# Recurrent branch of a hybrid trunk: the next tile's convolution between two scans, one decay square on ScalarE, one modulation row copied ahead of the roots

## What was changed

The convolution of tile i+1 is issued between the two directions' scans of tile i, and for i = 1 and 2 one weight split (`early_lo_part`) goes with it. The square of the second direction's decay moves from VectorE to ScalarE, behind its decay tanh and behind the first direction's scaled input (`s_rm`), as both use tile Q. ScalarE now takes the first latent half of x1 and copies modulation row 2 before the roots of tile 0. TensorE computes all of `z_unit(1, 0)` before the second group of eight transposes, which then run in one go.

```diff
             z_unit(0, 0)
-            z_unit(1, 0, range(0, 4))
+            z_unit(1, 0)
             pe.wait_ge(s_xs, 8)
-            for n in range(KD, KD + 4):
-                turn_in(n)
-            z_unit(1, 0, range(4, KD))
-            for n in range(KD + 4, 2 * KD):
+            for n in range(KD, 2 * KD):
                 turn_in(n)
             z_unit(0, 1)
...
-                    A_(AA[d][:], RH[d][:], ACT.Exp, ...)
+                    ins = A_(AA[d][:], RH[d][:], ACT.Exp, ...)
+                    if d:
+                        ins.then_inc(s_ra, 1)
                     A_(RH[d][:], RH[d][:], ACT.Tanh, ...).then_inc(s_ra, 1)
+                act.wait_ge(s_ra, 4 * i + 2)
+                act.wait_ge(s_rm, 2 * i + 1)
+                A_(Q[:], AA[1][:], ACT.Square).then_inc(s_ra, 1)
...
             take_x(1, ("c",))
-            rec_root(0)
             take_x(1, (0,))
             mod_row(2)
+            rec_root(0)
             take_x(1, (1,))
...
                 for d in range(2):
-                    dve.wait_ge(s_ra, 2 * i + d + 1)
+                    dve.wait_ge(s_ra, 4 * i + 2 * d + 1)
                     stt(out=IH[d][:], in0=IH[d][:], scalar=1.0, in1=U[i % 2][:], op0=ALU.add, op1=ALU.mult)
                     if d:
-                        dve.wait_ge(s_rm, 2 * i + 1)
-                    link(tt(Q[:], AA[d][:], AA[d][:], ALU.mult))
+                        dve.wait_ge(s_ra, 4 * i + 4)
+                    else:
+                        link(tt(Q[:], AA[0][:], AA[0][:], ALU.mult))
                     stt(out=RH[d][:], in0=Q[:], scalar=1.0, in1=RH[d][:], op0=ALU.add, op1=ALU.mult).then_inc(s_rm, 1)
...
-            def rec_scan(i):
-                for d in range(2):
+            def rec_scan(i, parts):
+                for d in parts:
...
+                if 1 not in parts:
+                    return
...
+            conv(0)
             for i in range(NI):
-                conv(i)
                 if i == 1:
                     for what, a in SPLIT[0:7]:
                         early_lo_part(what, a)
-                elif i > 1:
-                    early_lo_part("z", 2 * i + 4)
                 gelu_poly(i)
...
-                rec_scan(i)
+                rec_scan(i, (0,))
+                if i < NI - 1:
+                    conv(i + 1)
+                if 1 <= i < NI - 1:
+                    early_lo_part("z", 2 * i + 6)
+                rec_scan(i, (1,))
```

## What the kernel has to compute

```python
def rglru_direction(u, wa, ba, wx, bx, lam, h0, reverse):
    r = sigmoid(einsum(u, wa) + ba)
    ig = sigmoid(einsum(u, wx) + bx)
    log_a = -LRU_C * r * softplus(-lam)
    a = exp(log_a)
    b = sqrt(-expm1(2.0 * log_a)) * (ig * u)
    a_cum, b_cum = lax.associative_scan(_linear_combine, (a, b), axis=1, reverse=reverse)
    return b_cum + a_cum * h0[:, None, :]

def token_mixer(h, ...):
    z = h @ w_in                       # split in z_x, z_g, z_p, z_f
    hf, hb = recurrent_branch(z_x, ...)   # 4-tap convolution, then both directions
    y_a = (hf + hb) * gelu(z_g)
    y_p = pool_branch(z_p, ...)
    y_f = fourier_branch(z_f, ...)
    return concatenate([y_a, y_p, y_f]) @ w_out

mod = silu(c) @ mod_w + mod_b          # six rows of 1024
hx = rms_norm(x, norm_mix_g) * (1 + mod[1]) + mod[0]
x = x + mod[2] * token_mixer(hx, ...)
x = x + mod[5] * hier_moe(modulate(rms_norm(x, norm_ffn_g), mod[3], mod[4]), ...)
return rms_norm(x, final_norm_g)
```

## The kernel as it stood

| | before |
|---|---|
| time, median of 3 | 896.38 us (895.96 to 897.86) |
| profiled execution, its own time | 897.66 us |
| span of the profile | 895.9 us |
| TensorE busy | 797.0 us (89%) |
| VectorE busy | 615.8 us (69%) |
| ScalarE busy | 435.1 us (49%) |
| GpSimd busy | 193.8 us (22%) |
| mean granted TensorE clock | 0.949 |

### Its profile

The page is one execution under the profiler, slowest core; times in us unless marked ns, Lnnn a source line. Parts: engine busy times, 40 slices in busy tenths (PEclk is TensorE's granted clock), DMA queues, the critical chain, the costliest instruction groups (busy, mean ns, idle before and its releaser), DMA issues.

```text
span 895.9 us, 12282 instructions
## 1 busy us (share of the span) xinstructions
PE 797.0 (89%) x3985; PEld 594.7 (66%) x3986; DVE 615.8 (69%) x705; ACT 435.1 (49%) x539; POOL 193.8 (22%) x192
## 2 busy tenths in 40 slices
PE   2989998997989999995479998999999999899970
PEld 1555443475756778874468887888878888788860
DVE  2230589887868864546877895588965889646865
ACT  3232166484756622234246663366653677334553
POOL 1007993000000000000302133121431216332110
PEclk9899999998989999998689999999999999999985
DMA  9955744200200826226676996959979699946776
GB/s 357 342 137 183 239 141 142 94 24 24 93 2 24 323 76 235 110 100 220 225 256 214 345 375 222 313 179 348 375 213 328 194 368 378 367 121 222 265 229 244
DMA packets 85180, 193.65 MB, mean 216 GB/s; under 512 B 10644, under 2 KB 23074, under 8 KB 85150
## 3 DMA queue, kind: packets, MB, share of 16 engines
q1 hardware_dynamic: 77730, 167.51, 51.6%
q0 software_dynamic: 7056, 25.15, 11.3%
q10 hardware_dynamic: 364, 0.60, 0.2%
HBM read 169.12 MB, written 24.66 MB: 216 GB/s over the span
## 4 chain that ended last, share of the span: by engine, by line
PE 48%; DVE 15%; DMA 12%; POOL 10%; issue 7%; ACT 5%; DVEq 1%; POOLq 1%; SPq 1%; ACTq 0%
PE bank L1157 5%; PE bank L1159 5%; PE bank L1158 5%; DMA mixed_rows<-ysc,idg 5%; PE bank L862 4%; PE bank L1047 3%; PE bank L910 3%; PE bank L1048 3%; PE bank L1049 3%; PE bank L1178 3%; PE bank L1180 3%; PE bank L1179 3%; DMA xg<-normed_rows,idg 3%; POOL C L679 2%; DMA mfirst<-in_mod_w 2%
## 5 line engine op out<-in xcount | busy, mean ns | idle before, releaser
L1837 DVE TENSOR_TENSOR gu<-raw_gu,gu 128x2048 fp32r<-128x2048 f32 x64 | 145.4, 2287 | 34.2 <-ACT gu L1476 34.1
L1157 PE MATMUL bank<-gu,xp 128*128 128x512 f32 x368 | 146.3, 398 | 3.5 <-issue 2.1
L1476 ACT ACTIVATE gu<-raw_gu 128x2048 fp32r<-128x2048 f32 x64 | 122.6, 1919 | 52.7 <-PE bank L1159 47.9
L1159 PE MATMUL bank<-gu,xp 128*128 128x512 f32 x368 | 144.3, 392 | 0.0
L1158 PE MATMUL bank<-gu,xp 128*128 128x512 f32 x368 | 143.8, 391 | 0.0
L862 PE MATMUL bank<-hT,wring 128*128 128x512 f32 x192 | 87.8, 604 | 0.0
L1999 DVE TENSOR_TENSOR dn<-raw_dn,dn 128x1024 fp32r<-128x1024 f32 x64 | 75.9, 1220 | 10.7 <-ACT dn L1512 8.3
L1157 PEld LDWEIGHTS bank<-gu,xp 128*128 128x128 f32 x368 | 69.7, 189 | 17.9 <-issue 2.5
L1159 PEld LDWEIGHTS bank<-gu,xp 128*128 128x128 f32 x368 | 69.5, 189 | 14.9
L1158 PEld LDWEIGHTS bank<-gu,xp 128*128 128x128 f32 x368 | 69.6, 189 | 13.7
L1178 PE MATMUL bank<-dn,hp 128*128 128x512 f32 x184 | 75.1, 408 | 4.0 <-DVE hp L2021 4.0
(11 more groups left out here) (341 smaller groups left out, 1462.5 us busy)
## 6 DMA issues: line engine op xcount, KB each, us to landing
raw_gu<-in_expert_w_gate SPq DMA_DIRECT2D x64, 512.0 KB
raw_gu<-in_expert_w_up SPq DMA_DIRECT2D x64, 512.0 KB
raw_dn<-in_expert_w_down SPq DMA_DIRECT2D x64, 512.0 KB, 9.2
mring<-in_mod_w SPq DMA_DIRECT2D x18, 1024.0 KB, 6.1
mfirst<-in_mod_w SPq DMA_DIRECT2D x6, 1024.0 KB, 18.7
wring<-in_w_in SPq DMA_DIRECT2D x12, 512.0 KB, 3.7
xt<-in_x SPq DMA_DIRECT2D x2, 2048.0 KB, 11.7
xr<-in_x SPq DMA_DIRECT2D x8, 512.0 KB, 3.7
```

Source lines behind the costliest of these rows:

```text
L1157: pe.matmul(bank[g][:], x_hi, w_hi, start=k == 0, stop=False)
L1159: mm = pe.matmul(bank[g][:], x_lo, w_hi, start=False, stop=k == KD - 1)
L1476: A_(gu[j][0][:], raw_gu[j][:], ACT.Copy).then_inc(s_hgu, 1)
L1837: tt(gu[j][1][:], raw_gu[j][:], gu[j][0][:].bitcast(F32), ALU.subtract).then_inc(s_logu[j], 1)
```

## On the chip

The edit saved 0.85% of the run time.

| | before | after |
|---|---|---|
| time, median | 896.17 us (895.94 to 897.86) | 888.97 us (888.58 to 889.23) |
| ratio | | 0.9915, 95% interval 0.9898 to 0.9932 |
| profiled execution, its own time | 897.66 us | 888.99 us |
| span of the profile | 895.9 us | 887.2 us |
| TensorE busy | 797.0 us | 795.1 us |

The kernel is 7.2 us faster. The interval allows 6.1 to 9.1 us.

The account below looks back on a forecast made before the run. The recurrent tiles were taken to be bound by one serial loop from convolution through gates, tanh, roots and scans to the next convolution. Gains of 4.0 + 0.6 + 1.6 + 1.5 = 7.7 us gave 888.7 us, range 884.5 to 893.5.

Parts of the forecast that it names:

- the square: Second direction's decay square moved from VectorE to ScalarE: nothing expected in tiles 1 and 2, 0.6 us in tile 3.
- the transposes: At 45 to 53 us TensorE is busy 5.45 of 8 us; the half projection tile fills part, about 1.5 us.
- the row copy: Tile 0, row 2 copied before the roots: about 3.7 us back, 2.1 lost to ScalarE's new square, net 1.6.
- the handovers: Convolution early, so gates lie ready between recurrent tiles: 2.0 us net at each of two handovers, 4.0 in all.
- The strongest opposing case: ScalarE's square delays every root, tile 0's convolution waits for its input, outputs finish later: about 899 us; slower 0.05.

## Afterwards

### Why the total was right and two of its terms were not

The predicted 888.7 us came true with 888.97, direction and size. The sum behind it was near for the square and for the transposes, but it had the two large terms, the row copy and the handovers, the wrong way round. Their errors cancelled, and that is luck. From the start of tile 0's convolution to the last recurrent output the two traces differ by 5.4 us: 3.4 from the row copy net of the square, 1.0 from the handovers and 1.0 from the square in tiles 1 to 3. The forecast had 1.6, 4.0 and 0.6; its fourth term, the transposes, lies ahead of that stretch.

**The main cause of the gain is the modulation row that ScalarE copies ahead of tile 0's roots.** With that reorder alone the kernel took 887.86 us against 896.13; with the whole change but that reorder it took 893.87. In TensorE's program the products of the next row wait for that copy, and the projection's products stand behind them. It had waited 4.32 us for the copy, which stood behind a table load and two roots of 3.7 us in ScalarE's order. With the reorder alone it waited 0.58 us.

- *The row copy, forecast at 3.7 us less 2.1 for the square, net 1.6.* This step failed in size. The waits were foreseen well: 3.74 us for the reorder, 2.0 us given back to the square in the whole change (2.53 us of wait with it, 0.55 without). What was left out is the granted clock. Behind 4.32 us of idle TensorE it stood at 0.50 (1.2 GHz) for the next 1.9 us, and 24 pieces of work took 6.2 us that took 4.6 behind a short wait. So the idle time cost its length and then some: 1.6 us here, 2.7 in another execution with the same wait, and 2.5 behind a wait of 6.27. Net of the square the two traces show 3.4 us at tile 1's first gate tanh, twice the forecast; with the reorder alone undone the kernel after was 6.15 us later at the last output, and 4.9 us slower in the times.

- *The handover, forecast at 2.0 us at each of two, 4.0 in all: the gates ready 3.2 us sooner, 1.0 of it by waits for gates that would go away, less 1.2 for a weight split put in front of the second scan.* This step failed. With the convolution moved alone the kernel took 895.09 us against 896.13, no difference that can be told from none (at best 2.6 us). The mechanism was there: three gate units lay ready, and tanh began as soon as the old output was finished. But the three units that are ready fill all three banks, so TensorE must then wait for that output, 4.14 us in tile 2. In the kernel after it came back at 1.2 GHz: its next three units took 4.64 us where the same work had taken 2.31 just before, and ScalarE waited 1.23 and 1.02 us for them. The first tanh began 1.26 us after the last step of the old output began, not 10.00, so 8.7 us sooner; convolution and split, now in front of the second scan, took 6.4 of these. The 2.3 us left per handover are a little more than forecast. But from the first tanh to the second scan input it then took 16.8 us instead of 14.0 in tile 2, and 15.5 instead of 14.6 in tile 3: the waits for gates grew where they were to go away. So tile 2 came out 0.4 us behind in the trace, and tile 3 gained 1.4. In the kernel before, TensorE idled too, 4.67 us ahead of tile 2's gates at a clock of 0.67 behind it, but ScalarE was loading its table meanwhile and then waited only 0.39 us for a unit. That the clock is what took the gain is shown by the kernel in which throwaway products filled the new idle time: clock at 1.00, three units in 2.42 us, waits of 0.27 and 0.17, 13.8 us from tanh to scan input in both tiles, and 882.69 us in all, 6.3 less than the kernel after.

- *The square, forecast at nothing in tiles 1 and 2 and 0.6 us in tile 3.* Near: 0.76 us measured in tile 3 and 0.3 in the two others together. ScalarE's square of 1.26 us stands ahead of the table load and the roots, and the first scan waits for its root: VectorE idled 1.20 and 1.38 us for it in tiles 1 and 2, about what it had saved. With the square put back on VectorE the kernel took 887.92 us against the 888.97 of the kernel after, not slower. Moving it brought nothing that the times show.

- *The transposes in one go, forecast at 1.5 us.* Near: 2.2 us alone (0.7 to 3.3). The row it was read from came from one execution, in which the input landed at 42.5 us. In another execution of the same code up to that point it landed at 40.7 and the products in front took 1.7 us longer, and there was no idle time to fill; in a third it landed at 40.6, and the idle time was 1.04 us. A gain read from a wait for a transfer is a gain of some executions.

- *The stages behind.* The lead at the last recurrent output (9.63 us) was 9.67 at the output projection's last split and 9.68 at the first gather of the experts, and 8.7 at the end of the span. One expert stage gave back 1.6 us at once: the second gather stood 8.1 us ahead, with TensorE's clock at 0.81 over the first 30 us of the experts against 0.89 before. Why the clock was lower there wasn't tested, and whether it is the cause of what was given back is not shown. The lead in the profile is also larger than that of the medians (8.7 against 7.2 us), as the profiled execution of the kernel before took 897.66 us, 1.5 above its median.

The strongest opposing case, outputs later because ScalarE's square delays the roots and the convolution waits for its input in tile 0, had its parts (square 2.0 us in tile 0, outputs of tiles 0 and 1 about 8.7 and 2.8 us later, counted from tile 0's convolution), but tile 0's later output held up nothing: in the trace the gates of tile 1 waited for TensorE's projection, as before.

### What to carry to other kernels

When TensorE waits for one small copy, look what stands ahead of it in the copying engine's order; moving it ahead of work whose delay held up nothing was worth as much as the whole change. Price an idle stretch of TensorE by its length and by the slow stretch behind it, both read from the rows, and before moving work earlier ask whether the engine then only idles at another place: here filling that place with throwaway products brought 6.3 us, more than the move itself. Real work in that place was not tried. Read a gain that comes from a transfer's landing from several executions.

### What the runs showed of the hardware

The granted clock fell behind idle stretches of TensorE as short as 2.55 us (16 transposes in 3.63 us instead of 1.91) and not behind others of 2.53 us (16 products in 1.04 us), so the length of the idle time alone didn't decide it. Behind idle times of 4.14, 4.32 and 6.27 us it fell each time. Nor did the length set how long the slow stretch lasted: behind 4.32 us of idle time the same 24 pieces of work took 6.2 us in one execution and 7.3 in another. Windows wholly behind an idle time stood at 0.50 and those well into steady work at 1.00; the values between are averages over a change. The Trainium skill, TensorE: Matmul & The Clock Gate, Part 1, says that the throttled state is the default and that activity releases it, with only two levels for a single busy core. The traces agree: 0.50 at 207.0 to 211.7 us in the kernel after, and 1.00 in the same place once throwaway products filled the idle time.

While GpSimd worked on the pooling, VectorE's operations between SBUF tiles took longer: tile 0's convolution 18.4 us against 5.36 for the same work of tile 1. In the kernel before, the scaled scan input took 3.08 us at 133.3 and 1.49 at 143.6, just after GpSimd's last pooling operation had ended. The two only coincide in the traces; no run took the pooling away.
